# An encoder block on eight cores: reordered first units, ALiBi's diagonal as a factor, values one unit later

## The diff under test

- First feed-forward: the units of the third weight pair on the first block come before the second half of the second block. Squares, roots, scalings and turns of x's tiles 6 to 11 move to other units; x is loaded in pieces of two tiles.
- Memory queries: the first two projections wait for the first 4 and 8 tiles of hT, not for all 16; the first uses another bank.
- Neighbourhood: of the last pair's work, key jobs 48 and 50 are copied by ScalarE; the zeroing of `dqa` is done by GpSimd, `zero_keys(0)` and this zeroing ahead of the merge's first loads.
- Differential stage: the correction matmul goes; VectorE multiplies the exponential's diagonal tile (both maps) by a loaded factor. The values of U-1 come at the start of iteration U. VectorE's work of a block is split up (`squares`, `copy_q`) with the diagonal products in between; ScalarE's block end comes at key tile 8, not 6.

```diff
-        N1_SQUARES = {0: (4, 5), 3: (6, 7), 11: (8, 9, 10, 11), 16: (12, 13, 14, 15)}
-        N1_ROOTS = {1: (4, 2, 5), 3: (6, 2, 6), 13: (8, 4, 7), 17: (12, 4, 8)}
-        N1_SCALED = {2: (4, 5), 5: (6, 7), 14: (8, 9), 18: (12, 13)}
-        N1_TURNED_GATE = {3: (4, 5), 14: (8, 9), 15: (10, 11)}
-        N1_TURNED_UP = {5: (6, 7), 18: (12, 13), 20: (14, 15)}
+        N1_SQUARES = {0: (4, 5), 4: (6, 7), 9: (8, 9), 11: (10, 11), 16: (12, 13, 14, 15)}
+        N1_ROOTS = {1: (4, 2, 5), 7: (6, 2, 6), 13: (8, 4, 7), 17: (12, 4, 8)}
+        N1_SCALED = {2: (4, 5), 8: (6, 7), 14: (8, 9), 18: (12, 13)}
+        N1_TURNED_GATE = {3: (4, 5), 15: (8, 9)}
+        N1_TURNED_UP = {8: (6, 7), 15: (10, 11), 18: (12, 13), 20: (14, 15)}
...
-            if i in (2, 14):
-                for t in range(4 if i == 2 else 8, 6 if i == 2 else 10):
+            if i in (2, 15):
+                for t in (4, 5) if i == 2 else (8, 9):
                     dve_norm_tile(e, 1, t, 0)
-            if i == 14:
+            if i == 15:
                 dve_scaled(e, 10)
                 dve_scaled(e, 11)
...
-            order = [(range(4), blocks[0]), (range(4), (512, 768)), (range(4), (768, 1024)), ((4, 5), blocks[0]),
+            order = [(range(4), blocks[0]), (range(4), (512, 768)), ((4, 5), blocks[0]), (range(4), (768, 1024)),
                      ((4, 5), blocks[1]), (range(6), blocks[2]), (range(6), blocks[3])]
...
+                if i < 3:
+                    e.wait_ge(sm["n2_hT"], (4, 8, 16)[i])
...
-            e.wait_ge(sm["n2_hT"], 16)
...
+            def diff_keys(job):
+                bank = bk((7, 2)[job % 2])
+                c = slice((job - 48) * 512, (job - 47) * 512)
+                e.activation(out=dk[0][0][0:64, c], in_=bank[0:64, :], func=AF.Copy)._wait_ge(sm["a_job"], job + 1)
+                e.activation(out=dk[0][1][64:128, c], in_=bank[64:128, :], func=AF.Copy).then_inc(sm["a_freek"], 1)
...
-                        e.matmul(ps[:, c:512], lhsT=kk, rhs=ql[:, c:512], start=True, stop=False)
-                        ins = e.matmul(ps[:, c:c + 128], lhsT=identb[:], rhs=corr[:, h, :], start=False, stop=True)
+                        ins = e.matmul(ps[:, c:512], lhsT=kk, rhs=ql[:, c:512], start=True, stop=True)
...
+                if kt // 4 == blk % 4:
+                    e.wait_ge(sm["d_diag"], 4 * blk + kt % 4 + 1)
...
             for U in range(256):
+                if U:
+                    values(U - 1)
                 e.wait_ge(sm["d_exp"], U + 1)
                 if U + 2 < 256:
                     scores(U + 2)
-                values(U)
                 jobs(U)
+            values(255)
...
-                if blk and kt == 6:
+                if blk and kt == 8:
                     block_end(blk)
...
+            def diagonal(blk, j):
+                h, U = blk // 4, 16 * blk + 4 * (blk % 4) + j
+                if blk % 4 == 0 and j == 0:
+                    e.wait_ge(sm[f"d_corr{h % 2}"], 16 * (h // 2 + 1))
+                E = dE[U % 3].rearrange("p (m q) -> p m q", m=2)[:, :, 128 * j:128 * j + 128]
+                e.tensor_tensor(out=E, in0=E, in1=corr[h % 2].unsqueeze(1).to_broadcast([128, 2, 128]), op=ALU.mult
+                                )._wait_ge(sm["d_exp"], U + 1).then_inc(sm["d_diag"], 1)
...
             for blk in range(16):
+                n = blk % 4
+                if n == 0:
+                    diagonal(blk, 0)
                 if blk:
                     block_end(blk)
+                else:
+                    for j in range(1, 4):
+                        diagonal(0, j)
+                if n == 1:
+                    diagonal(blk, 0)
                 if blk < 15:
                     free_q(bk(7), blk + 1, JOB["q", blk])
+                if n == 1:
+                    diagonal(blk, 1)
+                if blk:
+                    squares(blk)
+                if n == 1:
+                    diagonal(blk, 2)
+                if blk < 15:
+                    copy_q(blk + 1, JOB["q", blk])
...
+            zero_keys(e, 0)
+            e.memset(dqa[0], 0.0).then_inc(sm["d_zero0"], 1)
             pool_merge(e, 1, 0)
             pool_merge(e, 1, 1)
-            zero_keys(e, 0)
```

More of the change, by code:

```diff
@@ L27 @@
 SEMS = (
-    ["xa0", "xa1", "xa2", "xa3", "xb0", "xb1", "xb2", "xb3", "x2", "x3", "par", "mwq", "ident", "mem", "wkv0", "wkv1", "nab", "wout", "gfin",
-     "wsl0", "wsl1", "wdq", "wdk", "wdv", "wm0", "wm1", "wg0", "wg1", "out0", "out1", "out2", "out3", "eps", "setup"]
-    + [f"n{s}_{k}" for s in (1, 2, 3, 4) for k in ("ss", "ln", "rstd", "hb", "tr", "hT", "ob")]
+    ["xa0", "xa1", "xa2", "xa3", "xb0", "xb1", "xb2", "xb3", "x2a", "x2", "x3", "par", "mwq", "ident", "mem", "wkv0", "wkv1", "nab", "wout", "gfin",
+     "wsl0", "wsl1", "wdq", "wdk", "wdv", "wm0", "wm1", "wg0", "wg1", "out0", "out1", "out2", "out3", "eps"]
+    + [f"n{s}_{k}" for s in (1, 2, 3) for k in ("ss", "ln", "rstd", "hb", "tr", "hT")] + ["n4_ss", "n4_ln", "n4_rstd", "n4_ob"]
     + ["table"]
@@ L34 @@
                           "qp", "q", "s", "exp", "pv", "rc", "on", "ot", "oT")]
-    + [f"a_{k}" for k in ("w0", "w1", "w2", "one", "job", "free", "bias", "s", "exp", "mul", "pv", "rc", "on", "oT")]
-    + [f"d_{k}" for k in ("zero", "zero0", "zk", "con", "con1", "aug0", "aug1", "job", "free", "qr", "s", "exp", "acc", "raw", "rc", "w",
+    + [f"a_{k}" for k in ("w0", "w1", "w2", "one", "job", "free", "freek", "bias", "s", "exp", "mul", "pv", "rc", "on", "oT")]
+    + [f"d_{k}" for k in ("zero", "zero0", "zq", "zk", "diag", "corr0", "corr1", "con", "con1", "aug0", "aug1", "job", "free", "qr", "s", "exp", "acc", "raw", "rc", "w",
                           "ms", "ln", "rs", "wn", "oT")]
@@ L95, in build_corr @@
     d = np.maximum(np.arange(128)[:, None] - np.arange(128)[None, :], 0)
-    return np.stack([-2.0 * sl * d for sl in SLOPES], axis=1).astype(np.float32)
+    return np.exp(np.stack([-2.0 * sl * d for sl in SLOPES])).astype(np.float32)
 def build_nc():
@@ L119, in build_nc @@
     qaug_d = din("qaug", [2, 4, 512])
-    corr_d = din("corr", [128, 4, 128])
+    corr_d = din("corr", [4, 128, 128])
     nab_d = din("nab", [8, 21, 128, 128])
@@ L220, in build_nc @@
     wn = rv(65536, 1024, BF16)
-    corr = rv(66560, 1024, BF16, "p (h q) -> p h q", h=4)
+    corr = [rv(66560 + i * 512, 512, F32) for i in range(2)]
     dv = [rv(80000 + b * 4224, 4224, BF16, "p (t c) -> p t c", t=NT) for b in range(2)]
@@ L287, in act_norm_beside @@
                     e.wait_ge(sm[f"xb{t - 4}"], 16)
-                elif t % 4 == 0:
-                    e.wait_ge(sm[f"x{t // 4}"], 16)
+                elif t % 2 == 0:
+                    e.wait_ge(sm["x2a" if t == 8 else f"x{t // 4}"], 16 if t < 12 else 32)
                 square(e, 1, t)
@@ L311, in dve_norm_behind @@
         def dve_norm_behind(e, i):
-            if i in (5, 14, 18, 20):
-                t0 = {5: 6, 14: 10, 18: 12, 20: 14}[i]
+            if i in (8, 15, 18, 20):
+                t0 = {8: 6, 15: 10, 18: 12, 20: 14}[i]
                 for t in (t0, t0 + 1):
@@ L370, in load_x @@
         def load_x(e, i):
-            e.dma_start(out=xs[:, 4 * i:4 * i + 4, :],
-                        in_=x_d[512 * i:512 * (i + 1), :].rearrange("(t p) d -> p t d", p=128)).then_inc(sm[f"x{i}"], 16)
+            for t in (4 * i, 4 * i + 2):
+                e.dma_start(out=xs[:, t:t + 2, :], in_=x_d[128 * t:128 * (t + 2), :].rearrange("(t p) d -> p t d", p=128)
+                            ).then_inc(sm[f"x2a" if t == 8 else f"x{i}"], 16)
         def load_x_tile(e, t):
@@ L464, in pe_ffn @@
                     if t % 4 == 0:
-                        done = ((14, 16, 22, 28) if s == 1 else (6, 12, 18, 24))[t // 4]
+                        done = ((10, 16, 22, 28) if s == 1 else (6, 12, 18, 24))[t // 4]
                         e.wait_ge(sm[f"f{s}_glu"], done if gi == 0 else u0 + 4 * ncg - 3 + t // 4)
@@ L617, in pe_memkv @@
                 pe_norm_tile(e, 2, 14 + t)
+        QBANK = {0: 5, 1: 2, 3: 2}
         def pe_mem(e):
@@ L624, in project @@
                 h, n = i // 4, i % 4
+                if i < 3:
+                    e.wait_ge(sm["n2_hT"], (4, 8, 16)[i])
                 for k in range(KD):
-                    ins = e.matmul(bk(2 if i in (1, 3) else 7), lhsT=wmq[h][:, k, :], rhs=hT[:, k, n * 512:(n + 1) * 512],
+                    ins = e.matmul(bk(QBANK.get(i, 7)), lhsT=wmq[h][:, k, :], rhs=hT[:, k, n * 512:(n + 1) * 512],
                                    start=(k == 0), stop=(k == KD - 1))
@@ L687, in queries @@
                 h, n = i // 4, i % 4
-                e.activation(out=mq[h][:, n * 512:(n + 1) * 512], in_=bk(2 if i in (1, 3) else 7), func=AF.Copy,
+                e.activation(out=mq[h][:, n * 512:(n + 1) * 512], in_=bk(QBANK.get(i, 7)), func=AF.Copy,
                              scale=128.0 ** -0.5)._wait_ge(sm["m_qp"], i + 1).then_inc(sm["m_q"], 1)
@@ L801, in window, with wait_free, freed @@
```

(81 more changed lines are left out.)

## The program it belongs to

```python
x = x + 0.5 * swiglu(rmsnorm(x, ffn1_norm), w_gate, w_up, w_down)      # d_ff = 2816
h = rmsnorm(x, mix_norm)
proj = h @ w_in        # NA q, k, v | diff q, k, v | memory q
# A: neighbourhood attention, 8 heads of 64, window 8 x 16 on a 32 x 64 grid, learned bias
# B: differential attention, 4 heads, two maps of 64, values of 128:
alibi = -slopes[:, None, None] * abs(qpos[:, None] - kpos[None, :])[None]
p1 = softmax(q1 @ k1.T * scale + alibi); p2 = softmax(q2 @ k2.T * scale + alibi)
o_diff = rmsnorm((p1 - lam * p2) @ v, diff_subln) * (1 - lam_init)
# C: cross-attention, 4 heads of 128, into 256 memory tokens
g = sigmoid(h @ w_gate + b_gate)
x = x + (g[0] * y_na + g[1] * y_diff + g[2] * y_mem) @ w_out
x = x + 0.5 * swiglu(rmsnorm(x, ffn2_norm), ...)
return rmsnorm(x, final_norm)
```

## The kernel as it stood

| | |
|---|---|
| time, median of 3 | 1824.3 us |
| profiled execution: time, span | 1824.92 us, 1823.3 us (cores 1814.9 to 1823.3) |
| TensorE busy | 1763.9 us (97%) |
| VectorE busy | 824.5 us (45%) |
| ScalarE busy | 722.7 us (40%) |
| GpSimd busy | 143.3 us (8%) |
| chain that ended last | PE 90%, DMA 3%, ACT 2%, DVE 2%, issue 2%, POOL 1% |
| L1193 exponential of a differential unit, 128x1024 | 256 of 1024 ns |
| L1115 values of a differential unit, 128x129 | 2048 of 220 ns |

### One profiled run, no edit

How to read it: one execution, slowest core, us unless ns; L and a number is a source line. 1 busy time by engine, 2 the same in 40 slices (tenths; PEclk the granted TensorE clock), 3 DMA queues, 4 the chain that set the end, 5 groups by cost and what they waited for, 6 DMA issues and landing times.

```text
span 1823.3 us, 29464 instructions; the slowest of 8 cores (1814.9 to 1823.3 us)
## 1 busy us (share of the span) xinstructions
PE 1763.9 (97%) x11955; PEld 941.1 (52%) x12160; DVE 824.5 (45%) x1417; ACT 722.7 (40%) x1050; POOL 143.3 (8%) x170
## 2 busy tenths in 40 slices
PE   6999999999999999999999999999999999999998
PEld 3544444444554457654567777654454444444443
DVE  4433331422743267874455444545552333314228
ACT  5400111021843247752577877872451101110115
POOL 2010000000010101211100000001100100000000
PEclk9999999999999999999999999999999999999999
DMA  9470513413072535625110100116620704133004
GB/s 209 109 92 1 63 20 46 58 24 33 15 65 24 55 29 55 61 23 52 14 19 2 19 2 1 19 12 73 84 47 0 93 1 61 21 47 58 1 1 185
DMA packets 149154, 81.88 MB, mean 45 GB/s; under 512 B 90336, under 2 KB 137728, under 8 KB 149024
## 3 DMA queue, kind: packets, MB, share of 16 engines
q0 software_dynamic: 145440, 67.71, 30.4%
q1 hardware_dynamic: 3584, 12.29, 1.9%
HBM read 133.00 MB, written 8.39 MB: 78 GB/s over the span
## 4 chain that ended last, share of the span: by engine, by line
PE 90%; DMA 3%; ACT 2%; DVE 2%; issue 2%; POOL 1%; DVEq 0%; SPq 0%; ACTq 0%; POOLq 0%
PE P L472 16%; PE B L427 16%; PE P L741 9%; PE B L443 8%; PE P L443 8%; PE B L1115 6%; PE B L754 4%; PE P L1097 4%; PE B L827 2%; PE B L833 2%; PE B L626 2%; DMA xs<-x 2%; PE B L1336 2%; PE P L1336 1%; PE B L1065 1%
## 5 line engine op out<-in xcount | busy, mean ns | idle before, releaser
L485 ACT ACTIVATE R<-B 128x512 f32<-128x512 f32 (+1 forms) x180 | 105.7, 588 | 701.0 <-PE B L427 700.9
L427 PE MATMUL B<-hT,R 128*128 128x512 bf16 (+1 forms) x1408 | 332.7, 376 | 4.2 <-DVE hT L342 1.9
L472 PE MATMUL P<-R 128*128 128x512 bf16 x1379 | 310.8, 379 | 3.6 <-DVE xs L519 1.3
L1193 ACT ACTIVATE R<-P 128x1024 bf16<-128x1024 f32 x256 | 255.1, 1024 | 59.6 <-PE P L1097 38.6
L519 DVE SCALAR_TENSOR_TENSOR xs<-P,xs 128x512 f32<-128x512 f32 x256 | 176.8, 691 | 110.9 <-PE P L472 110.2
L427 PEld LDWEIGHTS B<-hT,R 128*128 128x128 bf16 x1440 | 141.1, 98 | 165.9 <-issue 5.5
L472 PEld LDWEIGHTS P<-R 128*128 128x128 bf16 x1408 | 132.1, 97 | 176.4 <-issue 30.1
L741 PE MATMUL P<-hT,R 128*128 128x512 bf16 x753 | 179.9, 381 | 5.1 <-DMA R<-w_gate 4.3
L503 DVE TENSOR_TENSOR R<-B,R 128x512 bf16<-128x512 f32 (+1 forms) x90 | 61.2, 680 | 238.5 <-PE B L443 226.2
L443 PE MATMUL B<-hT,R 128*128 128x512 bf16 (+1 forms) x703 | 166.1, 376 | 0.9
L443 PE MATMUL P<-hT,R 128*128 128x512 bf16 (+1 forms) x710 | 165.7, 374 | 0.5
(11 more groups left out here) (170 smaller groups left out, 1710.2 us busy)
## 6 DMA issues: line engine op xcount, KB each, us to landing
R<-ffn_w_gate POOLq DMA_DIRECT2D x22, 512.0 KB, 8.6
R<-ffn_w_up POOLq DMA_DIRECT2D x22, 512.0 KB, 11.8
R<-ffn_w_down POOLq DMA_DIRECT2D x6, 1536.0 KB, 18.4
y<-R SPq DMA_DIRECT2D x15, 512.0 KB, 2.7
R<-w_in POOLq DMA_DIRECT2D x28, 256.0 KB, 6.0
R<-w_gate POOLq DMA_DIRECT2D x24, 256.0 KB, 4.7
R<-nab POOLq DMA_DIRECT2D x4, 1344.0 KB, 16.9
xs<-x POOLq DMA_DIRECT2D x2, 2048.0 KB, 36.0
```

The costliest lines, as they stand in the source:

```text
L427: ins = e.matmul(bk(u % 2)[:, 0:q1 - q0], lhsT=wgs[s][sl][:, k, cc * 128:(cc + 1) * 128], rhs=hT[:, k, q0:q1], start=(k == 0), stop=(k == ...
L472: ins = e.matmul(bk(4 + d % 2), lhsT=actT[:, c, t * 128:(t + 1) * 128], rhs=wds[gi % 2][:, c, j * 512:(j + 1) * 512], start=(c == 0), stop ...
L485: e.activation(out=sgs[u % 2][:, 0:q1 - q0], in_=bk(u % 2)[:, 0:q1 - q0], func=AF.Silu)._wait_ge(sm[f"f{s}_gate"], u + 1).then_inc(sm[f"f{ ...
L1193: e.activation(out=dE[U % 3], in_=pairs[U % 2][:, :], func=AF.Exp, bias=-SLOPES[blk // 4] * 512.0 * abs(kt // 4 - blk % 4))._wait_ge(sm["d ...
```

## A guess before measuring

TensorE, busy 97% of the span and nearly serial, was taken as the bound. Terms 0.5 + 1.4 + 1 + 4.5 + 6 - 1.5, about 12 us, took 1824.3 to 1812 us, range 1804 to 1819.

## On the chip

About level: a run takes 0.42% less time than it did.

The changed kernel takes 1816.95 us (median of 4 runs, 1815.2 to 1817.61) against 1824.45 us for the kernel before in the same comparison: ratio 0.9958, 95% interval 0.9946 to 0.9971, 7.5 us less. In some executions, whichever the kernel, the cores of one die run longer at a lower granted clock; all ratios here leave those out.

A forecast was written before the change was run, and what follows sets the result against it.

The forecast's parts named there:

- Block starts: Differential stage: query work ahead of each block's first values hides about 0.43 us in 14 blocks, 6 us gained.
- The correction matmuls: Differential stage, diagonal: each removed bias matmul advances TensorE's line by 0.05 us; about 80 of 128 count, 4.5 us gained.
- The products on VectorE: Differential stage: 64 diagonal products of some 0.4 us mostly end in time; those queued behind copies cost 1.5 us.
- The first feed-forward: First feed-forward: closing tile 6's wait and slow units gives about 3.8 us, a new third-block wait costs about 3; net 0.5.
- The memory queries: Memory queries: the 1.41 us wait for the last hT tiles goes, 1.4 us gained.
- The neighbourhood stage: Neighbourhood: moving two key copies (2 x 1.4 us) and a 1.8 us zeroing off VectorE gives perhaps 1 us.

## Afterwards

### Why the prediction was right, and where its terms were not

The main cause of the 7.5 us is the order of the values in the differential stage. A block's first values may not start before VectorE has copied the last block's accumulators out; in the kernel before this held TensorE for 0.43 us at 14 block starts. With the values one unit later, a piece of the query projection (0.43 us) stands there instead. Changed alone in the kernel before, this order made the kernel 5.7 us faster (ratio 0.9969, 0.9956 to 0.9982) and the stage 6.07 us shorter, of 7.2 for the whole change. The other change of this stage, products on VectorE in place of correction matmuls on TensorE, added 1.1 us to that.

- Block starts, predicted 0.43 us in 14 blocks, 6 us: right, 6.07 us measured alone.
- The correction matmuls, predicted 4.5 us for 80 of 128: mechanism right, too small. Left out alone they gave 5.50 us of the stage and 5.8 us of the kernel, the price of about 100 matmuls. A 0.22 us record that advances the line by 0.05 or 0.06 us has to be priced by the advance. The Trainium skill ("TensorE: Matmul & The Clock Gate", section "Wait — 56ns, not 53.3ns?") gives 55.6 ns from start to start for 128 columns at full clock; the trace agrees within its 0.01 us steps (0.05 and 0.06 us).
- The products on VectorE, predicted to cost 1.5 us: mechanism right, too small. Beside the two gains of 6.07 and 5.50 us the stage gave only 7.2, so 4.4 us came back, if the two add up. By the ends of ScalarE's exponentials these stand in the first block (1.1 us, where VectorE makes three products only after the merge), the fourteenth (0.7), behind the last exponential (0.7), and at 0.1 to 0.3 us each in eight other blocks; 3.4 us of them are waits in 7 places of the trace. A product takes 0.424 us, as expected from its 0.4. The Trainium skill ("VectorE: DVE Perf Modes", section "The TRN2 errata — SBUF-src ops pay a fixed extra latency per instruction") gives (N+151)/0.96 ns for an add of two fp32 tensors, checked there at 512 and 2048 columns. An estimate by this formula for the 256 columns here is 424 ns, and the measured median is 424 ns, though here a bf16 tile is multiplied by an fp32 factor.
- The delay is what makes the products bearable. With the values put back into their own iteration the changed kernel was 9.3 us slower than the kernel before (ratio 1.0051), with 13.0 us of waits for the product. Order and product are not two separate gains: the product without the delay loses more than the matmuls cost.
- The first feed-forward, predicted to gain 0.5 us net: this step failed in sign, by two missized terms. The prediction took 3.8 us for closing TensorE's 2.09 us wait for tile 6 of x and the slow units behind it, and 3 us for a new wait ahead of the third block of 512 tokens, which left 0.3 us for the slower stretch behind that. The 3.8 us were read from one core. Over the 8 cores the closed wait had been 0.31 to 2.42 us, with slow units behind it on 2 cores only, and closing it gained 2.2 us in the mean of the cores (from the first unit to unit 14: 39.2 in place of 41.4 us). The new waits came where and as large as predicted: 1.03 us and, in place of 0.47, 2.36 us and more, 3.0 us in the mean. Behind them the granted clock fell to half on 5 of 8 cores, and from the third block to the first down product these took 44.7 to 46.1 us in place of 43.6, 0.9 us in the mean of all 8. That is a loss of 1.7 us in the mean and 1.3 in the median; against the other two traces with the old first feed-forward, it is up to 2.7 us. With the turns of tiles 8 to 11 put back where they were, the second wait was 0.47 to 0.63 us, no core's clock fell there, this stretch became 3.3 us shorter, and the kernel gained 9.8 us over the kernel before instead of 7.5.
- The memory queries, whose first projections no longer wait for the last tiles of hT, were predicted to gain 1.4 us and gained 1.6 us, the same on every core. The neighbourhood stage, where two key copies and a zeroing left VectorE, was predicted to gain 1 us and gained 0.8 us in this pair of traces; two kernels that leave this stage as before were 0.2 and 0.7 us shorter there as well, so its gain lies between 0.1 and 0.8 us and is not shown more closely. Both are read from the traces alone; their parts were not tried one by one.

The time fell inside the range, 5 us above the value: 1.3 us more from the matmuls, the order and the memory queries were outweighed by 2.9 us more for the products, 1.8 us in the first feed-forward and 0.2 us in the neighbourhood stage. That leaves 8.3 us of the 11.9 in the prediction's sum; the measured 7.5 us agree with it within the interval of the ratio (5.3 to 9.9 us). That the matmuls gave 1.0 us more than was put made up for a third of what the products cost beyond theirs; this part is luck.

### What to carry to other kernels

When an accumulator must be emptied before it is used again, put a piece of independent work of the same engine between the last use and the next: here moving the values by one unit gave 5.7 us, with no work removed. Before work moves from a full engine to an idle one, give the result a unit of slack; the idle share of the receiving engine says nothing about the few places where its queue is behind. When an order is changed to close a wait, follow the next deadline of the same chain: here a wait that had ended at 41 us was closed, and turns moved one unit later opened waits of 3.4 us in all that ended at 66 and 70 us. Before a stall is priced, look at it on every core: the one read here at 2.09 us on one core was 0.31 to 2.42 us on the eight, and the slow units behind it stood on two.

### What was not expected of the hardware

The clock fell behind a wait of 2.36 us on TensorE (granted clock 0.58 from 70 to 77 us on one core, the eight matmuls 3.57 us in place of 1.89), and not on all cores. In the changed kernel this wait lasted 2.36 to 2.74 us, and the clock fell on 5 of 8 cores; three with 2.36 us kept theirs. In the run with the values back, which has the same first feed-forward, it fell on 8 of 8 (2.36 to 2.67 us). In the kernel before, it fell on 2 of 8 behind the wait for tile 6 (2.09 and 2.30 us), and not on the two cores that waited 2.21 and 2.42 us. Waits of 0.47 to 0.63 us ahead of the third block were followed by it on none. So the length of the wait alone does not decide; what else does was not tried. The Trainium skill ("TensorE: Matmul & The Clock Gate", section "What's actually happening") names two levels, 1.2 and 2.4 GHz; the records of the six profiled executions show shares of 0.5 and 1.0 and nothing between.
